# A two-layer streaming encoder on eight cores: order of the first frame transposes, and of the last transposes at the seam of the layers

### Which function is being tuned?

```python
def attn_project(x, w_in, pos):                     # layer 0
    q, k, v, g = jnp.split(x @ w_in, [2048, 2560, 3072], axis=-1)
    q = partial_rope(q.reshape(B, T, N_HEADS, HEAD_DIM), pos)
    k = partial_rope(k.reshape(B, T, N_KV_HEADS, HEAD_DIM), pos)
    ...
# layer 0: scores over a window of chunks with sinks, y = (o * silu(g)) @ w_out
def conv_project(x, w_in):                          # layer 1
    a, b, g = jnp.split(x @ w_in, 3, axis=-1)
    return a * jax.nn.sigmoid(b), g
def conv_tail(u_padded, g, w_dw, b_dw, ln_g, ln_b, w_out):
    c = depthwise_conv(u_padded, w_dw)              # width 31, causal
    c = layer_norm(c + b_dw, ln_g, ln_b)
    return (jax.nn.silu(c) * jax.nn.silu(g)) @ w_out
# after each layer: x = layer_norm(ALPHA * x + y, post_ln_g[i], post_ln_b[i])
```

### Which lines change?

**At the start.** The tile `psT` becomes two of the same size, used in turn. The transposes of tile p wait for the evacuation of tile p - 2, which used the same banks, instead of tile p - 1. In the list of events, tile 2's `x` moves from ahead of group 1's second half to behind it, directly ahead of tile 3's `x`. All other tiles keep their places. ScalarE's evacuation of tile 2 moves with the event.

**At the seam.** In channel tile 0 an event `x` 8 (tile 8's transposes on TensorE, its evacuation on ScalarE) stands between a and b of range 1, and an event `x` 9 (the state's transposes) between g of range 1 and a of range 2.

```diff
@@ conv_order
+    if ct == 0:
+        return [("a", 0), ("b", 0), ("g", 0), ("a", 1), ("x", 8), ("b", 1), ("g", 1), ("x", 9), ("a", 2), ("b", 2), ("g", 2)]
@@ stage_a
     for i in range(10):
-        if 1 <= i < 9:
+        if i == 2:
+            ev.append(("x", 2))
+        if 2 <= i < 9:
             ev.append(("x", i + 1))
         tok("k", 0, i, i < 2)
@@ build_nc
-        psT = ps(es, "psT", [128, 2048], BF)
+        psT = [ps(es, "psT%d" % i, [128, 2048], BF) for i in range(2)]
@@ tensor_engine
-                if p >= 1:
-                    pe.wait_ge(*((xT_act, p // 2 + 1) if p % 2 else (xT_dve, p // 2)))
+                if p >= 2:
+                    pe.wait_ge((xT_act, xT_dve)[p % 2], p // 2)
                 for kk in range(16):
-                    ins = pe.transpose(out=psT[:, kk * 128:(kk + 1) * 128],
+                    ins = pe.transpose(out=psT[p % 2][:, kk * 128:(kk + 1) * 128],
...
-                if ct == 0 and part == "a" and r == 2:
+                if part == "x" and r == 8:
                     x1_transposes(8)
+                elif part == "x":
                     pe.wait_ge(x1T_act, 9)
                     pe.wait_ge(st_ld, 16)
...
-                if part == "c":
+                elif part == "c":
@@ scalar_engine
                     if ct == 0 and r == 0:
                         x1_cast(8)
-                    if ct == 0 and r == 1:
-                        x1_evac(8)
+                elif part == "x" and r == 8:
+                    x1_evac(8)
```

More of the change, by code:

```diff
@@ L846, in scalar_engine @@
                 act.wait_ge(xT_pe, p + 1)
-                act.activation(out=B1[:, :, p * 128:(p + 1) * 128], in_=psT[:].rearrange("p (k n) -> p k n", k=16),
+                act.activation(out=B1[:, :, p * 128:(p + 1) * 128], in_=psT[p % 2][:].rearrange("p (k n) -> p k n", k=16),
                                func=AF.Copy).then_inc(xT_act, 1)
@@ L1072, in vector_engine @@
                 dve.tensor_copy(out=B1[:, :, p * 128:(p + 1) * 128],
-                                in_=psT[:].rearrange("p (k n) -> p k n", k=16)).then_inc(xT_dve, 1)
+                                in_=psT[p % 2][:].rearrange("p (k n) -> p k n", k=16)).then_inc(xT_dve, 1)
             elif ev[0] == "tok":
```

### Where does the old version spend its time?

How to read it: one execution, slowest core, us unless ns; L and a number is a source line. 1 busy time by engine, 2 the same in 40 slices (tenths; PEclk the granted TensorE clock), 3 DMA queues, 4 the chain that set the end, 5 groups by cost and what they waited for, 6 DMA issues and landing times.

```text
span 1172.5 us, 20706 instructions; the slowest of 8 cores (1165.3 to 1172.5 us)
## 1 busy us (share of the span) xinstructions
PE 1105.3 (94%) x7111; PEld 624.3 (53%) x7168; DVE 595.4 (51%) x1120; ACT 436.2 (37%) x916; POOL 348.6 (30%) x315
## 2 busy tenths in 40 slices
PE   3999999999999999999999999999999998569996
PEld 1544444445555654444566666666666665324442
DVE  1411566667878527777303323222222336279996
ACT  1311565656555312222212222222222224357773
POOL 2211111112322330000024433333344445116565
PEclk9999999999999999999999999999999999769998
DMA  9996454094555396336267998666667775952333
GB/s 141 160 156 103 68 73 61 14 143 60 88 73 73 91 180 153 144 144 137 82 85 101 161 124 134 110 97 94 100 99 108 108 115 110 178 163 108 118 115 146
DMA packets 103153, 132.40 MB, mean 113 GB/s; under 512 B 5294, under 2 KB 92078, under 8 KB 97998
## 3 DMA queue, kind: packets, MB, share of 16 engines
q0 software_dynamic: 66448, 69.54, 44.8%
q1 hardware_dynamic: 36604, 61.54, 17.4%
HBM read 172.03 MB, written 29.70 MB: 172 GB/s over the span
## 4 chain that ended last, share of the span: by engine, by line
PE 78%; DMA 9%; DVE 6%; issue 4%; ACT 1%; POOL 0%; DVEq 0%; SPq 0%; ACTq 0%; POOLq 0%
PE psA L614 24%; PE pC L728 10%; PE pa L745 10%; PE pg L745 9%; PE pb L745 9%; PE pc L757 5%; DMA W<-waout 3%; PE pE L832 2%; DMA cw<-cwin 2%; DMA xb<-xcat 2%; PE pS L632 2%; DMA cs<-cst 2%; DVE x32e L1028 2%; PE pOD L650 2%; DVE zt L1234 1%
## 5 line engine op out<-in xcount | busy, mean ns | idle before, releaser
L614 PE MATMUL psA<-W,B 128*128 128x512 bf16 x865 | 200.2, 382 | 10.6 <-DMA W<-wina 6.4
L614 PEld LDWEIGHTS psA<-W,B 128*128 128x128 bf16 x896 | 83.9, 98 | 109.7 <-issue 17.7
L1344 POOL TENSOR_TENSOR E<-cmask,wpolys 128x1152 bf16<-128x1152 bf16 x64 | 133.8, 2121 | 3.0 <-PE pc L757 2.7
L745 PE MATMUL pa<-x1T,cw 128*128 128x368 bf16 (+1 forms) x768 | 127.5, 319 | 0.6 <-DMA cw<-cwin 0.3
L614 PE MATMUL psA<-B,W 128*128 128x368 bf16 x768 | 126.0, 320 | 0.0
L745 PE MATMUL pb<-x1T,cw 128*128 128x368 bf16 (+1 forms) x768 | 125.8, 317 | 0.0
L745 PE MATMUL pg<-x1T,cw 128*128 128x368 bf16 (+1 forms) x768 | 125.5, 317 | 0.0
L832 PE MATMUL pE<-Wk,G 128*128 128x512 bf16 x438 | 98.9, 385 | 2.6 <-DVE x32e L1028 2.0
L745 PEld LDWEIGHTS pa<-x1T,cw 128*128 128x128 bf16 x768 | 75.1, 98 | 44.0 <-issue 1.1
L745 PEld LDWEIGHTS pb<-x1T,cw 128*128 128x128 bf16 x768 | 74.7, 97 | 42.3
L614 PEld LDWEIGHTS psA<-B,W 128*128 128x128 bf16 x768 | 72.2, 98 | 46.9 <-issue 6.3
(11 more groups left out here) (152 smaller groups left out, 1491.6 us busy)
## 6 DMA issues: line engine op xcount, KB each, us to landing
cw<-cwin POOLq DMA_DIRECT2D x16, 1536.0 KB, 18.4
W<-wina POOLq DMA_DIRECT2D x20, 1024.0 KB, 17.9
x32c<-xcat SPq DMA_DIRECT2D x9, 1024.0 KB, 6.1
x1s<-x32c SPq DMA_DIRECT2D x9, 1024.0 KB, 3.8
x32e<-x1s SPq DMA_DIRECT2D x8, 1024.0 KB, 5.0
y_p<-x32e SPq DMA_DIRECT2D x8, 1024.0 KB, 3.9
xb<-xcat POOLq DMA_DIRECT2D x10, 512.0 KB, 27.1
us<-Ust SPq DMA_DIRECT2D x64, 72.0 KB, 8.4
```

The lines of the kernel that those rows point to most:

```text
L614: ins = pe.matmul(psA[c % 2][:, 0:cols], lhsT=lhsT(kk), rhs=rhs(kk), start=(kk == 0), stop=(kk == 15))
L745: ins = pe.matmul(phases(p[it % 2], n), lhsT=cw[ct % 2][:, kk, col * 128:(col + 1) * 128], rhs=x1T[:, kk, :, t0:t0 + n], start=(kk == 0), ...
L1344: pool.tensor_tensor(out=E4[k % NE][:], in0=cmask[:].unsqueeze(1).broadcast_to([128, 36, 32]), in1=wpoly[:, k, :].unsqueeze(2).broadcast_t ...
```

### How long did it take before?

| what | us |
|---|---|
| time, median of 3 runs | 1171.61 (1170.99 to 1171.93) |
| the profiled execution's own time | 1173.5 |
| its span, on its slowest core (core 2) | 1172.5 |
| its spans on the eight cores | 1165.3 to 1172.5 |
| TensorE busy | 1105.3 |
| VectorE busy | 595.4 |
| ScalarE busy | 436.2 |
| GpSimd busy | 348.6 |

### What did the forecast say?

TensorE, with 78% of the chain that ended last, was taken to bound the kernel. Seam 3.54 plus start 0.25 us gave 3.79 off the 1171.61 us median: 1167.8 us, with 8 in 10 between 1166.7 and 1170.2.

### Faster or slower?

New time over old: 0.9981, so close to no change.

| | before | after |
|---|---|---|
| time, median of 18 runs each, in turn on one chip | 1171.73 us | 1169.42 us |
| ratio, with its 95% interval | | 0.9981 (0.9974 to 0.9988) |
| the profiled execution's own time | 1173.5 | 1169.0 |
| its spans on the eight cores | 1165.3 to 1172.5 | 1160.0 to 1168.0 |

A forecast was written before the change was run, and what follows sets the result against it.

The forecast's parts named there:

- Seam, the wait: TensorE's wait at the state's transposes goes, so they start 1.79 to 1.91 us sooner; taken as 1.85 us.
- Seam, the clock: With the clock kept up at the seam, the projection a of range 2 gives 1.69 us more.
- The sum at the seam: Wait and clock together at the seam take off 3.54 us (3.48 to 3.60); only 1.85 where the clock did not fall.
- Start, what is late next: At the start, tile 3's transposes wait for its transfer, from 30.40 to 32.43 us, replacing waits of 1.64 and 0.39 us.
- Start, 0.25 us: In the first stage, group 2 starts at 33.32 instead of 33.57 us: 0.25 us won, bounds 0 and 0.5.
- The clock at the start: Rival: adjacent frame tiles let TensorE's clock fall at the start, costing 1.69 us, hence 1169.5 us; chance 0.27.
- The sign that the prediction named for being wrong: TensorE reaches the second channel tile less than 3 us earlier, or does so and the end has not moved by as much.
- Its sign for this rival: Eight or more matmuls of group 2 at the start take 0.43 us each.
- The output stage: Rival: waits in the last stage keep half the gain, 1169.7 us (0.09), or go the other way, 1166.4 us (0.06).
- the way to a slower kernel: Rival: the output stage's two waits lengthen by more than the 3.79 us won, 1174.6 us; chance 0.04.
- The likeliest case: Forecast as summed, seam and start both won: 1167.8 us, own range 1167.2 to 1168.7; chance 0.50.
- the wide one: Range to hold 8 in 10, 1166.7 to 1170.2 us, taking in the clock's case and some last-stage spread.

The follow-up runs named there:

- The filled wait: The kernel before, with ten matmuls of unused result put into its 1.93 us wait at the seam; ratio 0.9986, 1.58 us below before.
- the second call: The next four experiments, run on another chip than the first four; the kernel before took 1169.61 us there.
- tile 8 one group later: Changed kernel with the old order at the start, and tile 8's transposes between b and g of range 1; ratio 0.9975, 2.93 us below before.
- the half alone: The kernel before with only the seam's half of the change, first stage as before; ratio 0.9974, 2.60 us below before.
- the wait at the start filled: The changed kernel with seven matmuls of unused result between the transposes of tiles 2 and 3; ratio 0.9976, 2.54 us below before.
- two banks and the old order: The changed kernel with tile 2's transposes again ahead of group 1's second half; ratio 0.9965, 2.94 us below before.
- the start's half: The kernel before with only the start's half of the change, seam as before; ratio 0.9988, 0.11 us above before.

### Why was the prediction right or wrong?

- **Seam, the wait: right in kind,** and mis-sized by 0.16 us. Forecast 1.85 us (1.79 to 1.91). Measured between the start of a of range 1 and that of range 2, 11.02 us before and 9.33 after, it is 1.69. The wait at the cast came out at the upper end of its bracket, 0.30 us, and g holds TensorE 2.59 us ahead of the state's transposes instead of 2.49.
- **Seam, the clock: the right mechanism, and the reasoning for its size failed.** "With the clock kept, a of range 2 gives 1.69 more" holds to 0.02 us on a core whose clock had fallen. The prediction put it whole into the sum because seven of eight cores in one profile had the fall; two more traces showed four and three. The filled wait measures the term: 0.77 us on the average core, and 1.58 on the slowest. On the slowest core, which is the one that counts, the term thus came out near its size, by a way that the prediction did not name (a core with the fall is likely to be the last); that is luck.
- **The sum at the seam** is not reached in full. The wait and the clock, 1.69 and 1.58 us, would give 3.3 us on the slowest core; the kernels with the new seam came to 2.5 to 2.9. On the average core 1.69 + 0.77 = 2.5 us would be expected, or 2.7 with falls on 14 of 24 cores. In the second call it came out so (2.4 for the changed kernel, 2.8 with tile 8 one group later), in the first it did not (1.7 for the half alone, 1.8 with the wait at the start filled, 2.2 with two banks and the old order). Why is open. The one trace with the old seam in that call, that of the start's half, has three falls; by those 1.69 + 0.63 = 2.3 us would be expected there.
- **Start, what is late next: right.** Tile 3's transfer ends the new wait (1.85 and 2.28 us above, 2.03 forecast), and it leaves nearly nothing of 2.0 us of waits.
- **Start, 0.25 us: not seen.** The half alone came out 0.11 us above before, within its noise. What gain the rows leave room for comes from the second bank, not from the new order; the runs do not resolve that either.
- **The clock at the start,** a rival with 0.27 and 1169.5 us: its mechanism occurred, and its time is the one measured, 1169.42. In the profiled execution it lies on the cores that set the end: these three reached the seam some 2.4 us behind the four without a fall, and ended last (a fall at the seam cost 1.69 us, so not all of the 2.4 need be the clock). The sign that the prediction named for being wrong came true in this way: TensorE reached the second channel tile 1.59 us earlier, not 3. (Its sign for this rival, eight or more slow matmuls in group 2, did not quite: group 2 took 4.69 us instead of 3.62, which is five of them, as part of the slow time lay on tile 3's transposes.) In the calls of the experiments it did not show: no core fell there behind the new stretch in two traces (in one of them tile 3 was waited for 1.85 us at most), and the changed kernel was as fast as with the stretch filled. For the result's own 15 executions there is a hint that it was common: the cores' ends lie 6.6 us apart on average (standard error 0.4), as in kernels with falls (5.2 to 6.6), and not 3.8 to 4.7 as in those where the seam's or the start's falls were taken away. How much of the 1.5 us it cost there stays open.
- **The rule on transposes.** The Trainium skill (TensorE: Matmul & The Clock Gate, Part 4: PE-mode transpose) says that they do not count as busy for the clock in the way matmuls do. The runs bear this out only in part: a stretch with nothing but 32 transposes and a wait of 1.0 to 2.4 us left the clock up on 21 of 24 cores.
- **The output stage** as a rival in either direction, and as the way to a slower kernel: nothing of it was seen, within the scatter above.
- The likeliest case's own range, 1167.2 to 1168.7 us, missed the time; the wide one, 1166.7 to 1170.2, held it because it reached to the clock's case. The time lay in the wide range partly by luck. The chance of 0.71 for faster by more than 0.2% was too high for a gain of 0.19 to 0.20%; the cases that it names add up to 0.67 (0.50, 0.06 and 0.4 of 0.27).

### What carries over to other kernels?

A loss of clock seen behind a wait in one execution is a chance, not a constant: count on how many cores it is there, in a second profile too, before the whole of it goes into a sum, and measure it by filling the wait with matmuls that nobody reads. When two waits are closed by moving work together, look at what the transfer behind them will do and at how long TensorE then stands without matmuls; here a second bank alone gave the same, and kept work between the two. A wait that remains can be filled; keep the fill shorter than the wait on the core where it is shortest (1.56 us of matmuls in 1.93 us did not move the work behind them on any core).

### What did the runs show that was not expected?

- The clock fell at the old seam on seven, four and three of eight cores, with the same instructions and the same wait of 1.93 us each time.
- Taking the falls away narrowed the cores' ends from 6.4 to 3.8 us apart, and won twice as much on the slowest core as on the average one (1.58 against 0.77 us).
- The wait for the second half of the first weights, which the change does not touch, can let the clock fall too (on one core in each of four traces, behind waits of 1.99 to 2.49 us, and in no trace behind a wait of 1.93 us or less at this place), and the new order passes more of that loss on: group 2 started at 34.11 us on such a core, against 33.20 in the old order.
